# Weight sums of the seven-product down projection made ahead and parked in HBM; ScalarE copies four accumulation steps in block 2

## The diff under test

The four weight sums of every chunk are no longer made in the down stage. They are made ahead, in place, in two tiles that hold the chunk's raw down weights, and stored to a new HBM tensor `parked_sums`; the down stage loads what it needs at each step: the raw upper tile (steps 0 and 1), a parked tile (steps 2 and 5), the other parked tile over the upper one (steps 3 and 4), and the raw corner block a22 (step 6). In block 1 GpSimd makes the sums between the weight splits of the stages q1, xo1 and the start of ffn1 (chunks 3 to 7 in one go behind the split of the tenth of these 20 tiles). In block 2 VectorE makes them in the loop of gate and up products, four for each chunk. In block 2 ScalarE, and no longer VectorE, copies steps 0, 2, 3 and 6 of the first round from PSUM. Semaphore counts follow; some semaphores are shared with later uses.

```diff
@@ where the down stage takes its weights from
-        a11, a12 = lambda i: by_k(down_upper[i])[:, :, :, 0, :], lambda i: by_k(down_upper[i])[:, :, :, 1, :]
-        a21, a22 = lambda i: by_k(down_lower[i])[:, :, :, 0, :], lambda i: by_k(down_lower[i])[:, :, :, 1, :]
-        down_source = lambda name, s_, i: (a11(i), a12(i), spare_w(name, i), a21(i), a11(i), a12(i), a22(i))[s_]
+        upper_of = lambda i, k: by_k(down_upper[i])[:, :, :, k, :]
+        lower_of = lambda i, k: by_k(down_lower[i])[:, :, :, k, :]
+        down_source = lambda name, s_, i: (upper_of(i, 0), upper_of(i, 1), lower_of(i, 0), upper_of(i, 1), upper_of(i, 0), lower_of(i, 1),
+                                           spare_w(name, i))[s_]
+        sums_at = {"ffn1": W[:, 18:20, :], "ffn2": W[:, 0:2, :]}
@@ SyncE, block 2, in the loop of gate and up products
+                def move_block(c):
+                    at = c * 6 + (of.b0 - again - 6)
+                    for n in range(2):
+                        sp.dma_start(W[:, n, :], ap["wstream"][at + (4 + n)]).then_inc(s("block_moved"), 16)
+
+                def park_sums(c):
+                    sp.wait_ge(s("factor_made"), of.weight_sum(c, 0))
+                    sp.dma_start(parked_sums[c + (-1)].rearrange("n p t -> p n t"), sums_at[name]).then_inc(s("parked_moved"), 16)
...
                         store_hidden(c + (-1), 1)
+                        if name == "ffn2":
+                            park_sums(c + (-1))
                     sp.wait_ge(s("parts_split"), of.split(c, 7 * j + 7))
                     fetch(3, at + up)
+                    if name == "ffn2" and not j:
+                        sp.wait_ge(s("parked_moved"), of.sums_stored(c + (-2)))
+                        move_block(c)
@@ SyncE, down stage
-                for r in range(1, ROUNDS):
-                    u0 = STEP_UNITS * (r - 1)
+                for r in range(ROUNDS):
+                    u0 = STEP_UNITS * r
                     for i in range(ROUND):
-                        sp.wait_ge(s("factor_lo"), of.factor_low(u0 + 4 * ROUND + i))
-                        hidden_tiles(i, r, 0)
+                        sp.wait_ge(s("factor_lo"), of.factor_low(u0 + ROUND + i))
+                        down_sums(i, r)
...
                     for i in range(ROUND):
-                        sp.wait_ge(s("factor_lo"), of.factor_low(u0 + 5 * ROUND + i))
-                        down_tiles(i, r)
-                    for i in range(ROUND):
-                        sp.wait_ge(s("factor_lo"), of.factor_low(u0 + 6 * ROUND + i))
-                        hidden_tiles(i, r, 1)
-                        down_tiles_lower(i, r)
+                        sp.wait_ge(s("factor_lo"), of.factor_low(u0 + 2 * ROUND + i))
+                        down_corner(i, r)
+                    if r + 1 < ROUNDS:
+                        for i in range(ROUND):
+                            sp.wait_ge(s("factor_lo"), of.factor_low(u0 + 4 * ROUND + i))
+                            hidden_tiles(i, r + 1, 0)
+                            down_tiles(i, r + 1)
+                        for i in range(ROUND):
+                            sp.wait_ge(s("factor_lo"), of.factor_low(u0 + 6 * ROUND + i))
+                            hidden_tiles(i, r + 1, 1)
+                            down_tiles_lower(i, r + 1)
@@ SyncE, block 1, beside the weight loads of q1, xo1 and ffn1
-            loads(18, f1 - f1 % 2)
-            reordered(f1 - f1 % 2, f1)
+            q0 = BLOCK0["q1"]
+            loads(18, q0 + 3)
+            for b in range(q0 + 3, f1):
+                at = b - q0
+                if at == 3:
+                    move_block(0)
+                sp.wait_ge(s("weights_split"), b - 1)
+                load(b, b % 2)
+                if at in (4, 6, 8):
+                    park_sums((at - 4) // 2)
+                elif at in (5, 7, 9):
+                    move_block((at - 3) // 2)
+                elif at == 11:
+                    for n in range(3, 8):
+                        park_sums(n)
+                        move_block(n + 1)
+                elif at == 12:
+                    park_sums(8)
...
@@ GpSimd, block 1, beside the weight splits
-            split_blocks(BLOCK0["q1"] + 2, BLOCK0["ffn1"] + 4)
+            def weight_sums(n):
+                up_, low_ = (lambda k: sum_block("ffn1", 0, k)), (lambda k: sum_block("ffn1", 1, k))
+                pool.wait_ge(s("block_moved"), 32 * (n + 1))
+                pool.tensor_tensor(low_(1), low_(0), low_(1), ALU.add).then_inc(s("parts_summed"), 1)
+                pool.tensor_tensor(low_(0), up_(0), low_(0), ALU.subtract).then_inc(s("parts_summed"), 1)
+                pool.wait_ge(s("parts_summed"), 4 * n + 1)
+                pool.tensor_tensor(up_(0), low_(1), up_(0), ALU.subtract).then_inc(s("parts_summed"), 1)
+                pool.wait_ge(s("parts_summed"), 4 * n + 3)
+                pool.tensor_tensor(up_(1), up_(1), up_(0), ALU.subtract).then_inc(s("parts_summed"), 1)
+
+            for b in range(q0 + 2, BLOCK0["ffn1"] + 4):
+                split(b, b // 2, b % 2)
+                for n in {2: (0,), 4: (1,), 6: (2,), 9: range(3, 8), 10: (8,), 12: (9,)}.get(b - q0, ()):
+                    weight_sums(n)
@@ GpSimd, down stage: down_sum is gone
-                for r in range(ROUNDS):
-                    for i in range(ROUND):
-                        down_sum(0, r, i)
-                        down_sum(1, r, i)
-                    for i in range(ROUND):
-                        down_sum(2, r, i)
-                    for i in range(ROUND):
-                        down_sum(3, r, i)
@@ ScalarE, down stage
+                def step_copied(g):
+                    o0, half = STEP_TO[g]
+                    act.wait_ge(s("product_quarters"), of.unit(ROUND * (g + 1) - 1))
...
+                    for o in range(4):
+                        act.activation(W[:, o0 + o, half_of(half)], step_bank(g, o), ACT.Copy).then_inc(s("parts_copied"), 1)
...
                 for u in range(UNITS):
+                    if name == "ffn2" and u % ROUND == 3 and u // ROUND - 1 in COPY_STEPS:
+                        step_copied(u // ROUND - 1)
                     if u:
                         factor_high(u)
                     down_high(u)
@@ VectorE, block 2, in the loop of gate and up products (the same two calls in the last chunk)
                     hidden(*before)
+                    if j and not conv_tiles:
+                        weight_sums(c, False)      # two sums, behind a wait for the chunk's weights
                     up_second(c, j)
                     gate_second(c, j)
+                    if j and not conv_tiles:
+                        weight_sums(c, True)       # two sums
                     up_first(c, j)
@@ VectorE, down stage
                 def step_added(g):
+                    if not conv_tiles and g in COPY_STEPS:
+                        dve.wait_ge(s("parts_copied"), of.step_copied(g))
+                        dve.sem_inc(s("evacuated"), 4)
+                        return
...
-                        if not conv_tiles and g in (0, 2, 3, 6):
-                            ins = dve.tensor_copy(to, step_bank(g, o))
```

More of the change, by code:

```diff
@@ L50 @@
 POOL_LOWS = 4
+COPY_STEPS = (0, 2, 3, 6)
+STEP_TO = ((0, 0), (0, 0), (0, 1), (4, 1), (4, 1), (0, 1), (4, 0))
 FF_EVACUATED = 4 + 8 * BLOCKED + 4 + 4 * STEPS * ROUNDS + 8
@@ L150, in __init__ @@
         self.factors_high, self.factors_low, self.factors_made = (20 + UNITS + 2) * n, (16 + 2 * UNITS - POOL_LOWS + 2) * n, (16 + SUMS) * n
+        self.first_weight_sum, self.weight_sums = self.factors_made + 16, SUMS * n
+        self.sums_moved = 2 * BLOCKED * n + 8 * n
+        self.sums_parked = BLOCKED * n + 2 * n
     def quarters(self, c, n):
@@ L183, in copied, with step_copied, kept, weight_sum @@
         return c * 6 + (self.first_copied - 6 + n)
+    def step_copied(self, g):
+        return self.first_copied + 6 * BLOCKED + 4 * (COPY_STEPS.index(g) + 1)
+    def kept(self, n):
+        return self.step_copied(COPY_STEPS[-1]) + n
     def summed(self, c, n):
         return c * 8 + (self.first_summed - 8 + n)
-    def down_summed(self, n):
-        return self.first_summed + 8 * BLOCKED + n
+    def weight_sum(self, c, n):
+        return c * 4 + (self.first_weight_sum + n)
+    def blocks_moved(self, c):
+        return c * 32 + 16 * self.sums_moved
+    def sums_stored(self, c):
+        return c * 16 + 16 * (self.sums_parked + 1)
     def loaded(self, c, unit):
@@ L206, in factor_made @@
     def factor_made(self, n):
-        return self.factors_made + 16 + n
+        return self.first_weight_sum + self.weight_sums + n
 def unit_of(u):
@@ L218 @@
 FACTOR_SUM_AT = {(_n, _r, _i): _at + 1 for _at, (_u, _n, _r, _i) in enumerate(FACTOR_SUMS)}
[L221 to L227, removed]
+TILE_SEM = {(_kind, _i): _k for _i in range(5) for _kind, _k in (("first", _i), ("sums", _i), ("second", 5 + (_i > 1)), ("lower", 7), ("corner", 7))}
```

(118 more changed lines are left out.)

11 lines of the change are left out of this document (7 added, 4 removed).

## The program it belongs to

```python
def conv_glu(hn, w_up, conv_f_w, conv_f_b, w_down):        # block 1
    up = hn @ w_up
    gate = jax.nn.gelu(causal_dwconv(up[..., :D_FF], conv_f_w, conv_f_b), approximate=False)
    return (gate * up[..., D_FF:]) @ w_down                # (1024 x 2816) @ (2816 x 1024)
# block 2: the same without the convolution
```

## Where the time went without the edit

| what | value |
|---|---|
| time before, median of 3 runs | 2802.05 us (2798.27 to 2802.47) |
| the profiled execution's own time | 2792.09 us |
| its span | 2790.2 us |
| PE busy | 2713.7 us (97%) |
| VectorE (DVE) busy | 1776.0 us (64%) |
| GpSimd (POOL) busy | 1406.1 us (50%) |
| ScalarE (ACT) busy | 1132.6 us (41%) |
| DMA | 233.51 MB moved, mean 84 GB/s |

### Its profile

The page is one execution under the profiler, slowest core; times in us unless marked ns, Lnnn a source line. Parts: engine busy times, 40 slices in busy tenths (PEclk is TensorE's granted clock), DMA queues, the critical chain, the costliest instruction groups (busy, mean ns, idle before and its releaser), DMA issues.

```text
span 2790.2 us, 36063 instructions
## 1 busy us (share of the span) xinstructions
PE 2713.7 (97%) x13022; PEld 2228.3 (80%) x13022; DVE 1776.0 (64%) x2041; ACT 1132.6 (41%) x1874; POOL 1406.1 (50%) x782
## 2 busy tenths in 40 slices
PE   8999999999999999999999999999998999998999
PEld 6888788888788888778887777778876888887876
DVE  7888642335966666987835446893359433338896
ACT  4256622242433333433414425553456333333434
POOL 4323212214699998732566331543254878876142
PEclk9999999999999999999999999999999999999999
DMA  4101222111122223240422110332023222224403
GB/s 152 38 23 39 99 92 90 38 44 62 62 75 90 82 75 137 97 136 33 156 92 91 46 39 24 135 117 80 23 92 127 83 90 74 84 90 151 151 1 136
DMA packets 84198, 233.51 MB, mean 84 GB/s; under 512 B 8432, under 2 KB 8688, under 8 KB 83312
## 3 DMA queue, kind: packets, MB, share of 16 engines
q1 hardware_dynamic: 73824, 199.06, 21.0%
q10 hardware_dynamic: 10256, 32.86, 3.2%
HBM read 193.62 MB, written 38.27 MB: 83 GB/s over the span
## 4 chain that ended last, share of the span: by engine, by line
PE 70%; issue 13%; DVE 9%; POOL 4%; ACT 2%; DMA 1%; ACTq 0%; SPq 0%; POOLq 0%; DVEq 0%
PE products L870 20%; PE others L1331 14%; PE products L1331 12%; PE products L1403 5%; PE others L1403 4%; POOL w_lo L672 2%; PE products L964 1%; PE others L870 1%; PE products L1266 1%; DVE w_lo L3216 1%; DMA w_raw<-wstream 1%; DVE act_lo L3211 1%; DVE work L2686 1%; PE products L993 1%; POOL w_hi L669 1%
## 5 line engine op out<-in xcount | busy, mean ns | idle before, releaser
L669 POOL TENSOR_TENSOR w_hi<-w_raw,small 128x1024 fp32r<-128x1024 f32 x54 | 110.3, 2043 | 586.9 <-PE products L870 329.8
L870 PE MATMUL products<-act_hi,w_hi 128*128 128x512 f32 x864 | 347.1, 402 | 1.5 <-DVE act_lo L2642 1.3
L870 PE MATMUL products<-act_lo,w_hi 128*128 128x512 f32 x864 | 338.4, 392 | 0.0
L728 POOL TENSOR_TENSOR w_lo<-w_raw,w_hi 128x512 fp32r<-128x512 f32 x200 | 305.9, 1534 | 64.3 <-ACT w_hi L2132 64.3
L870 PE MATMUL products<-act_hi,w_lo 128*128 128x512 f32 x864 | 338.1, 391 | 0.0
L672 POOL TENSOR_TENSOR w_lo<-w_raw,w_hi 128x1024 fp32r<-128x1024 f32 x94 | 251.5, 2675 | 144.0 <-ACT w_hi L2485 139.8
L870 PEld LDWEIGHTS products<-act_hi,w_hi 128*128 128x128 f32 x864 | 163.0, 189 | 42.4 <-issue 7.4
L2132 ACT ACTIVATE w_hi<-w_raw 128x512 fp32r<-128x512 f32 x240 | 146.1, 626 | 117.8 <-PE products L1331 51.2
L870 PEld LDWEIGHTS products<-act_hi,w_lo 128*128 128x128 f32 x864 | 163.0, 189 | 34.7
L870 PEld LDWEIGHTS products<-act_lo,w_hi 128*128 128x128 f32 x864 | 163.3, 189 | 31.2
L964 PE MATMUL products<-act_hi,w_hi 128*128 128x512 f32 x408 | 166.0, 407 | 8.5 <-DVE act_lo L3671 4.9
(11 more groups left out here) (619 smaller groups left out, 7268.4 us busy)
## 6 DMA issues: line engine op xcount, KB each, us to landing
w_raw<-wstream SPq DMA_DIRECT2D x155, 512.0 KB, 3.4
w_raw<-wstream SPq DMA_DIRECT2D x168, 256.0 KB, 2.6
parked_hidden<-work SPq DMA_DIRECT2D x40, 512.0 KB, 3.0
raw<-wstream SPq DMA_DIRECT2D x28, 512.0 KB, 7.5
raw<-parked_hidden SPq DMA_DIRECT2D x20, 512.0 KB, 6.6
work<-parked_hidden SPq DMA_DIRECT2D x20, 512.0 KB, 7.6
work<-xT ACTq DMA_DIRECT2D x16, 512.0 KB, 8.9
work<-wstream SPq DMA_DIRECT2D x12, 512.0 KB, 6.0
```

The costliest lines, as they stand in the source:

```text
L669: pool.tensor_tensor(w_hi[:, slot, :], w_raw[:, slot, :], zeros, ALU.add)\
L728: pool.tensor_tensor(ring_lo[slot], part_source[(n - 1) % 7], ring_hi[slot].bitcast(F32), ALU.subtract)\
L870: last = pe.matmul(out[:, c], a[:, ws, w], x[:, k, c], start=(k == 0 and i == 0), stop=(k == KT - 1 and i == 2))
```

## Timing with the edit

Faster: a run takes 1.3% less time than it did.

The kernel after takes 2763.03 us (median of 4 runs, 2762.05 to 2764.97), the kernel before 2800.16 us beside it (4 runs, 2798.09 to 2802.47). The ratio is 0.9868 with a 95% interval of 0.9851 to 0.9885: faster by 37.1 us, 1.3%.

A forecast was written before the change was run, and what follows sets the result against it. The prediction took VectorE, slowed by GpSimd's weight sums beside it, to bound both down stages. From 2802 us it took 25 us of gain and added 4 us of cost: 2781 us, range 2768 to 2797 us.

The forecast's parts named there:

- VectorE limits them: Both down stages: VectorE, not TensorE, is the limit, busy for 129 of 140 us.
- missing matmuls at 4.42 per us: Down stages: 553 and 531 matmuls completed instead of 619 each, so 15 and 20 us lost, 35 together.
- Sum: 2802 - 25 + 4: Whole kernel: about 25 us gained in the down stages, 4 us of cost for added work, giving 2781 us.
- the chain at the start of each stage and some late transfers: Both down stages: what stays of the loss, estimated at a quarter to a third of the 35 us.
- 1 us for block 2's loop: Block 2's loop: four VectorE sums per chunk slow GpSimd by perhaps 1 us each; 1 us for the whole loop.
- round trips of sums, store and load: Block 1, chunks 3 to 7: 75 us of trips against 66.5 us of GpSimd idling, a stall of 2 us.
- a slowed attention: Block 1's attention: a slowed VectorE costs 1 us more.
- The 17 us for a round trip: Block 1: estimated time of each of four round trips of sums, store and load, plus 7 us for the first.
- the forecast's way to a slower kernel: Serial 25 us trips hold up xo1's weight splits some 35 us, GpSimd lags in block 2's loop: 2812 us; slower 0.08.
- a further relief: Block 2's down stage: ScalarE, busy for 53 of 140 us, relieves VectorE further; no time given.

The follow-up runs named there:

- second profile: The kernel before, unchanged, profiled and timed once more: 2797.24 us beside 2797.54 us, ratio 1.0001; the profiled execution took 2797.99 us.

## Looking back

### Why the forecast had the direction and the mechanism, but too small a gain

**The main cause.** The down stages were bound by VectorE, and VectorE was slowed by GpSimd's 40 weight sums in each. With the sums alone left out of the old kernel, and every wait kept, it took 2756.6 us instead of 2797.5 us, 40.9 us less, with both stages at TensorE's own pace of 190 us. The change takes the sums out of the stages and reaches 2763.0 us. With 40 sums put back into one of the new kernel's two stages, for no use, it took 2779.4 us.

**What bounds the stages: right.** The forecast said that VectorE limits them and that a low part takes 1.79 us beside a sum and 0.68 us alone. Sums that nobody uses, put back into block 2's stage of the new kernel, brought the operations back to 1.77 us, the stage from 197.2 to 211.1 us and the time from 2763.0 to 2779.4 us. With GpSimd writing by memset at the same places the time stayed at 2763.1 us. That the units waited for the sums themselves, and not for VectorE, is no large part: in block 2's stage all of TensorE's 13.2 us of idle time before the change ended with a low part of VectorE, in block 1's 7.0 of 8.5 us. The Trainium skill, "SBUF — State Buffer", section "Who interferes with whom", states this rule: a VectorE instruction with two inputs in SBUF contends with a GpSimd instruction that reads SBUF, not with one that only writes it, and one with at most one SBUF input, outside VectorE's 2-port modes, does not contend. The traces agree in all three cases: 0.68 us became 1.77 us beside a sum, 0.69 us stayed 0.69 us beside a memset, and the 25 additions with one input in PSUM that ran beside a sum took 669 to 689 ns, against a mean of 682 ns without sums.

**What the stages lose: right for the trace.** The forecast put 15 and 20 us, 35 together, from missing matmuls at 4.42 per us. In that profile the stages took 205.3 and 210.1 us; against 190.2 us each this is 15.1 and 19.9 us.

**The start of the sum: wrong.** "Sum: 2802 - 25 + 4" takes a loss read in one execution off the median of others. The profiled execution took 2792.1 us, 10 us less than the median it was subtracted from, and a faster execution of the same program can have lost less. A second profile, of an execution of 2798.0 us, had stages that lose 38.3 us, 3.3 us more; from median to median the sums cost 40.9 us and not 35. Without the sums four runs spread over 2.7 us, with them 23 runs over 10 us. In the first profile one sum was held up for 11.3 us beside a VectorE at full pace; in the second VectorE was slowed at that place, and block 1's stage became 3.1 us longer there. The same terms, taken off the profiled execution's own time, give 2792 - 25 + 4 = 2771 us. Of the 37.1 us of gain 27.1 us are the difference of the two profiled executions, and 10.0 us their distances from their medians. This step is the largest part of the miss.

**What stays of the loss: too high, and the wrong place.** The forecast left a quarter to a third of the 35 us, some 10 us, to "the chain at the start of each stage and some late transfers". The chain at the start cost nothing: block 1's stage is at TensorE's pace (190.3 us). Block 2's keeps 7 us, of a wait that the change makes, and 3.8 and 5.4 us in the traces of two other kernels with the same store. Step 0's result goes where the last chunk's sums lie; their store, issued behind the stage's first loads, took 14.0 us against a median of 4.9 us; TensorE idled 3.9 us, and ran at a granted clock of 0.50 (1.2 GHz) for 4 us after. That the store is what costs this is argued from the trace; no run moved the store. The wait stayed with the copy on VectorE (3.5 us idle).

**What is added: too high.** The forecast charged 4 us: 1 us for block 2's loop, 2 us for round trips of sums, store and load that would not fit into GpSimd's 66.5 us of idleness, 1 us for a slowed attention. The 17 us for a round trip came from no row; the round trips took 15 us each. So the forecast's way to a slower kernel, trips of 25 us each and 2812 us, did not come either. In the trace after, the last sums of the five chunks end at 599.9 us, just ahead of the next weight split:

```profile
564.94 1.27 POOL L813 TENSOR_TENSOR work<-work 128x512 f32<-128x512 f32 x1 [8.95 <-DMA work<-wstream]
579.90 1.28 POOL L813 TENSOR_TENSOR work<-work 128x512 f32<-128x512 f32 x1 [9.02 <-DMA work<-wstream]
594.77 1.28 POOL L813 TENSOR_TENSOR work<-work 128x512 f32<-128x512 f32 x1 [9.76 <-DMA work<-wstream]
598.62 1.28 POOL L818 TENSOR_TENSOR work<-work 128x512 f32<-128x512 f32 x1
600.76 1.89 POOL L760 TENSOR_TENSOR w_hi<-w_raw,small 128x1024 fp32r<-128x1024 f32 x1 [0.85 <-PE others L960]
```

The split waits 0.85 us and for TensorE, not for a sum: the room was used up to the last microsecond and nothing was lost. All that lies outside the down stages changed by 0.9 us (0.9 less ahead of them, 1.8 more between). That is within what this part differs by from trace to trace: 2373.1 to 2377.4 us in four traces with the added work, 2374.7 to 2377.4 us in three without it. So no cost of the additions or of the 58 MB more of DMA is seen there, apart from the late store.

**ScalarE's copies: worth nothing.** The forecast called them a further relief and gave them no time of their own. With them back on VectorE the time was 2762.1 against 2763.0 us: once the low parts take 0.69 us, VectorE is busy for 111 of 140 us in block 2's stage even with the copies, and no longer limits.

In numbers: from the forecast 2781 us down to the measured 2763.0 us are 18.0 us. Of these 10.0 us are the base (2802.05 instead of 2792.09 us), 1.9 us the distance of the new kernel's profiled execution from its median, 2.9 us the residue (25 us of gain forecast, 27.9 us in the traces), and 3.1 us the additions (4 us forecast, 0.9 us in the traces).

### What to carry to other kernels

Where VectorE is busy all the time, compare the durations of one form of its operations with and without GpSimd beside them: a mean of 973 ns over a minimum of 680 ns is a loss that the busy share hides. Here it paid to move GpSimd's reading to stretches where VectorE has room, even at the price of 58 MB more of DMA. A loss read in one trace belongs to that execution; take it off that execution's own time, and where the timed runs spread by more than the forecast's terms, ask whether the loss itself is what differs. Where a tile is stored and then written anew, look whether its store stands behind the next stage's burst of loads in the same queue; that an earlier store would have saved the 7 us here is expected and not shown.

### What the runs showed of the hardware

- Beside each other, a VectorE operation of 128x512 with two SBUF inputs mostly takes 1.77 us (alone 0.68 us) and a GpSimd sum of the same shape 1.6 us (alone 1.28 us), one of each in about 1.7 us; one after the other would be 1.96 us. But it can also be GpSimd that is held up: where VectorE's operations with two SBUF inputs came without a break, they stayed at 0.68 us, and single sums took 6.1, 8.9, 9.1 and 11.3 us in three traces. At the same place of the same program either can happen.
- The contention makes a kernel's time uncertain as well: executions spread over 10 us with the sums in both stages (23 runs), 4.8 us with them in one (4 runs), 2.7 to 3.4 us in four kernels with none (4 runs each). With so few runs beside the 23 this is a hint only.
- An idle gap of 3.94 us was followed by 4 us at a granted clock of 0.50 (1.2 GHz) in one execution, and a gap of 3.54 us, at the same place of a nearly equal kernel, by four matmuls of 1.21 us and then full pace at a granted clock of 1.00 in another. With gaps of 3.8 and 3.4 us in two further kernels the 4 us after showed 0.50 and 0.57, so the length of the gap alone does not tell which it will be.
- A store of 1 MB took 14.0 us (13.4 to 13.8 us in three other traces) with 5 loads of 512 KB issued in the 8 us before it, and more ahead of these, while 340 to 390 GB/s were moved.
